# Feed-forward input products on the centred input, with the deviation applied to their results, in three of four feed-forward stages

### What does this kernel compute?

```python
def layer_norm(x, g, b):
    xc = x - jnp.mean(x, -1, keepdims=True)
    var = jnp.mean(xc * xc, -1, keepdims=True)
    return xc * lax.rsqrt(var + LN_EPS) * g + b

def modulate(x, m, slot):
    return x * (1.0 + m[:, :, 3 * slot + 1]) + m[:, :, 3 * slot]

def swiglu_ffn(h, w_in, w_out):            # w_in 1024 x 5632, w_out 2816 x 1024
    a = h @ w_in
    return (jax.nn.silu(a[..., D_FF:]) * a[..., :D_FF]) @ w_out

for l in range(2):
    m = (silu(cond) @ w_mod[l] + b_mod[l]).reshape(..., 9, 1024)
    x = layer_norm(ALPHA * x + 0.5 * m[:, :, 2] * swiglu_ffn(modulate(x, m, 0), ...), ...)
    x = layer_norm(ALPHA * x + m[:, :, 5] * mixer(modulate(x, m, 1)), ...)   # l = 0 convolution, l = 1 DeltaNet
    x = layer_norm(ALPHA * x + 0.5 * m[:, :, 8] * swiglu_ffn(modulate(x, m, 2), ...), ...)
```

### What was edited?

In stages 2, 3 and 5 (`LATE`) the products take the centred input scaled by the modulation, without the reciprocal deviation and the shift. The shift enters as two more columns of the input (one for each group of tokens), so that a product is 386 columns wide, and its result carries the shift's product at its end. When a product is done, VectorE multiplies it by the reciprocal deviation; SiLU takes the shift's product as its bias, and the gated step adds the other one and multiplies, in one instruction for each group of tokens. Squares and variance are computed while the first products run. The normalised input, which the residual needs, is made in the first pass of the loop. GpSimd makes the low parts of the input there, in place of VectorE. In the loop the weights' two halves are raised and lowered between the steps of the gated product. The remaining hunks give the tiles of the input 386 columns in all stages, make the selector of the modulation sums smaller (`sum_w`) and replace one semaphore by another.

```diff
@@ -18,6 +18,8 @@
 NT = T // P
+TW = T + 2
+LATE = (2, 3, 5)
 GW = 64
...
@@ -73,15 +75,15 @@
         with ExitStack() as region:
-            h_hi = sb("h_hi", [P, KC, T], F32R, region)
-            h_lo = sb("h_lo", [P, KC, T], F32R, region)
+            h_hi = sb("h_hi", [P, KC, TW], F32R, region)
+            h_lo = sb("h_lo", [P, KC, TW], F32R, region)
         with ExitStack() as region:
             odd_inv = sb("odd_inv", [P, 2, NT, P], F32, region)
             odd_inv_t = sb("odd_inv_t", [P, 2, NT, P], F32, region)
             odd_qk_decay = sb("odd_qk_decay", [P, 2, NT, P], F32, region)
             odd_q_decay = sb("odd_q_decay", [P, 2, T], F32, region)
             odd_k_head = sb("odd_k_head", [P, T], F32, region)
-        sb("h_place", [P, 2 * KC, T])
+        sb("h_place", [P, 2 * KC, TW])
         h_full = sb("h_full", [P, 4, T])
...
@@ -647,6 +653,21 @@
                     pool.tensor_tensor(squares_at[a], squares_at[a], squares_at[b], ALU.add).then_inc(sum_g, 1)
+
+            def lower_centred(s):
+                norm = norm_of(s)
+                for o in range(KC):
+                    pool.wait_ge(h_hi_ready, KC * (s + 1) + o + 1)
+                    if o == 0:
+                        pool.tensor_tensor(h_lo[:, :, T:TW], h_shift[:, :, :], h_hi[:, :, T:TW].bitcast(F32), ALU.subtract)
+                    pool.wait_ge(h_ready, KC * (s + 1) + o + 1)
+                    pool.tensor_tensor(h_lo[:, o, 0:T], h_full[:, o % 4], h_hi[:, o, 0:T].bitcast(F32), ALU.subtract).then_inc(h_lo_ready, 1)
+                    if o in (3, 5, 7):
+                        j = o // 2
+                        pool.wait_ge(squared, KC * norm + o + 1)
+                        if j > 1:
+                            pool.wait_ge(sum_g, 3 * norm + j - 1)
+                        pool.tensor_tensor(square[:, 1], square[:, 1], square[:, 3], ALU.add).then_inc(sum_g, 1)
             def conv_on_pool():
...
@@ -794,6 +818,27 @@
                 act.activation(rstd[:, :], var_ps[:, 0:T], ACT.Sqrt, bias=eps[:, :]).then_inc(dev_ready, 1)
+
+            def centred_norm(s):
+                norm = norm_of(s)
+                act.wait_ge(folded, 3 * s + 3)
+                act.activation(h_hi[:, :, T:TW], h_shift[:, :, :], ACT.Copy)
+                for o in range(KC):
+                    act.wait_ge(centred, KC * norm + o + 1)
+                    for g, a, b in GROUPS:
+                        last = act.activation(h_hi[:, o, a:b], r[:, o, a:b], ACT.Copy, scale=h_scale[:, o, g:g + 1])
+                    last.then_inc(h_hi_ready, 1)
+                    if o >= 4:
+                        act.wait_ge((sum_v, sum_g)[o % 2], 3 * norm + o // 2 - 1)
+                    act.activation(square[:, o if o < 2 else 2 + o % 2], r[:, o], ACT.Square).then_inc(squared, 1)
+                act.wait_ge(var_added, norm + 1)
+                act.activation(rstd[:, :], var_ps[:, 0:T], ACT.Sqrt, bias=eps[:, :]).then_inc(dev_ready, 1)
+
+            def store_x(s, o):
+                act.wait_ge(normed, KC * s + o + 1)
+                n = (s // 3 * 3 + s % 3) * KC + o
+                act.activation(x[:, o], r[:, o], ACT.Identity, scale=params[:, COL_LNG + n:COL_LNG + n + 1],
+                               bias=params[:, COL_LNB + n:COL_LNB + n + 1]).then_inc(x_ready, 1)
             def delta_on_scalar(u0):
...
@@ -980,14 +1025,30 @@
                     f0 = FC * ffns[s]
-                    with act.Fori(0, FC // 2) as i:
+                    def in_pair(i, done=()):
                         for q in range(2):
-                            act.wait_ge(unit_used, u0 + 4 * i + 2 * q + 2)
-                            act.activation(silu_g[:, q], bank[2 + q][:, 0:T], ACT.Silu).then_inc(silu_ready, 1)
+                            if s in LATE:
+                                upper_w(u0 + 4 * i + 2 * q + RING, 2 * q, i + (u0 // RING + 2))
+                                act.wait_ge(scaled, 2 * g0 + 4 * i + 2 * q + 1)
+                                for g, a, b in GROUPS:
+                                    last = act.activation(silu_g[:, q, a:b], silu_g[:, q, a:b], ACT.Silu, bias=shift_g[:, q, g:g + 1])
+                                last.then_inc(silu_ready, 1)
+                                upper_w(u0 + 4 * i + 2 * q + 1 + RING, 2 * q + 1, i + (u0 // RING + 2))
+                            else:
+                                act.wait_ge(unit_used, u0 + 4 * i + 2 * q + 2)
+                                act.activation(silu_g[:, q], bank[2 + q][:, 0:T], ACT.Silu).then_inc(silu_ready, 1)
                             act.wait_ge(act_ready, f0 + 2 * i + q + 2)
                             act.activation(act_hi[:, ds(2 * i + q, 1)], act_full[:, ds(q, 1)], ACT.Copy).then_inc(act_hi_ready, 1)
-                            for j in range(2):
+                            for j in range(0 if s in LATE else 2):
                                 upper_w(u0 + 4 * i + 2 * q + j + RING, 2 * q + j, i + (u0 // RING + 2))
+                            for o in done[4 * q:4 * q + 4]:
+                                store_x(s - 1, o)
+
+                    g0 = FC * late_before(s)
+                    if s in LATE:
+                        in_pair(0, range(KC))
+                    with act.Fori(int(s in LATE), FC // 2) as i:
+                        in_pair(i)
                     if s == stages - 1:
...
@@ -1169,6 +1233,35 @@
                     meanwhile()
+                dve.wait_ge(dev_ready, norm + 1)
+                dve.reciprocal(rstd[:, :], rstd[:, :]).then_inc(rstd_ready, 1)
+                dve.wait_ge(rstd_ready, norm + 1)
+
+            def centred_norm(s):
+
+                norm = norm_of(s)
+                fold(s)
+                dve.wait_ge(folded, 3 * s + 3)
+                dve.wait_ge(mean_ready, s + 1)
+
+                def add_squares(j):
+                    dve.wait_ge(squared, KC * norm + 2 * j + 1)
+                    if j > 1:
+                        dve.wait_ge(sum_v, 3 * norm + j - 1)
+                    dve.tensor_tensor(square[:, 0], square[:, 0], square[:, 2], ALU.add).then_inc(sum_v, 1)
+
+                for o in range(KC):
+                    dve.tensor_tensor(r[:, o], r[:, o], mean_ps[:, 0:T], ALU.subtract).then_inc(centred, 1)
+                    if o >= 4:
+                        dve.wait_ge(h_lo_ready, KC * (s + 1) + o - 3)
+                    dve.wait_ge(centred, KC * norm + o + 1)
+                    for g, a, b in GROUPS:
+                        last = dve.tensor_scalar(h_full[:, o % 4, a:b], r[:, o, a:b], h_scale[:, o, g:g + 1], None, ALU.mult)
+                    last.then_inc(h_ready, 1)
+                    if o in (4, 6):
+                        add_squares(o // 2 - 1)
+                add_squares(3)
+                lower_w(UNIT0[s] + UNITS[s] - 1 + RING, (UNIT0[s] + UNITS[s] - 1) % RING)
                 dve.wait_ge(dev_ready, norm + 1)
...
@@ -1558,29 +1651,50 @@
                 if is_ffn[s]:
-                    f0 = FC * ffns[s]
-                    def in_pair(pair, taken=(), group=None, half=0):
+                    f0, g0 = FC * ffns[s], FC * late_before(s)
+                    def in_pair(pair, taken=(), group=None, half=0, centred=()):
                         for q in range(2):
                             if group is not None:
                                 for k in IN_SLICES[half + q]:
                                     gather_slice(group, k)
                                 if half + q == 5:
                                     copy_mod(group)
-                            if q:
+                            if q and s not in LATE:
                                 for g in taken:
                                     store_mod(g)
-                            dve.wait_ge(silu_ready, f0 + 2 * pair + q + 1)
-                            dve.tensor_tensor(act_full[:, q], silu_g[:, q], bank[q][:, 0:T], ALU.mult).then_inc(act_ready, 1)
+                            if s in LATE:
+                                dve.wait_ge(unit_used, u0 + 4 * pair + 2 * q + 2)
+                                dve.tensor_copy(shift_g[:, q], bank[2 + q][:, T:TW])
+                                dve.tensor_tensor(silu_g[:, q], bank[2 + q][:, 0:T], rstd[:, :], ALU.mult).then_inc(scaled, 1)
+                                dve.tensor_copy(shift_u[:, q], bank[q][:, T:TW])
+                                dve.tensor_tensor(act_full[:, q], bank[q][:, 0:T], rstd[:, :], ALU.mult).then_inc(scaled, 1)
+                                lower_w(u0 + 4 * pair + 2 * q + RING, 2 * q)
+                                dve.wait_ge(scaled, 2 * g0 + 4 * pair + 2 * q + 2)
+                                dve.wait_ge(silu_ready, f0 + 2 * pair + q + 1)
+                                for g, a, b in GROUPS:
+                                    last = dve.scalar_tensor_tensor(act_full[:, q, a:b], act_full[:, q, a:b], shift_u[:, q, g:g + 1],
```

(96 more changed lines are left out.)

### What did one profiled run look like?

The page is one execution under the profiler, slowest core; times in us unless marked ns, Lnnn a source line. Parts: engine busy times, 40 slices in busy tenths (PEclk is TensorE's granted clock), DMA queues, the critical chain, the costliest instruction groups (busy, mean ns, idle before and its releaser), DMA issues.

```text
span 1814.8 us, 28312 instructions
## 1 busy us (share of the span) xinstructions
PE 1742.4 (96%) x10641; PEld 1662.0 (92%) x10641; DVE 1239.2 (68%) x1914; ACT 796.1 (44%) x1305; POOL 321.0 (18%) x299
## 2 busy tenths in 40 slices
PE   5999999998999999999999999999999999999997
PEld 3999999798789999998999998999988978999996
DVE  3777777899577776877778678778455557444434
ACT  1333332788654444226444325556533335444321
POOL 1100011488320000111000014444221031000000
PEclk8999999999999999999999999999999999999998
DMA  8666677242136665763767674343100032444541
GB/s 296 197 204 203 183 219 210 59 142 68 61 102 193 197 205 164 234 201 104 213 205 209 185 211 117 94 104 105 30 15 12 13 96 65 129 130 118 161 123 50
DMA packets 370271, 255.49 MB, mean 141 GB/s; under 512 B 9747, under 2 KB 350339, under 8 KB 370179
## 3 DMA queue, kind: packets, MB, share of 16 engines
q1 hardware_dynamic: 369392, 253.94, 47.1%
q10 hardware_dynamic: 787, 0.32, 0.1%
HBM read 251.60 MB, written 2.62 MB: 140 GB/s over the span
## 4 chain that ended last, share of the span: by engine, by line
PE 82%; DVE 7%; POOL 4%; ACT 3%; issue 2%; SPq 1%; DMA 0%; POOLq 0%; DVEq 0%; ACTq 0%
PE bank L1717 24%; PE bank L1719 23%; PE bank L1718 23%; POOL conv L660 4%; PE bank L1947 2%; SPq L514 1%; PE bank L1959 1%; PE bank L1748 1%; ACT diag L1032 1%; DVE rstd L1173 1%; DVE r L1163 1%; DVE w_lo L1104 1%; PE bank L1928 1%; DVE h_full L1169 1%; PE bank L1794 1%
## 5 line engine op out<-in xcount | busy, mean ns | idle before, releaser
L1717 PE MATMUL bank<-h_hi,w_hi 128*128 128x384 f32 x1920 | 650.4, 339 | 11.0 <-POOL h_lo L641 3.0
L1719 PE MATMUL bank<-h_hi,w_lo 128*128 128x384 f32 x1920 | 643.4, 335 | 0.0
L1718 PE MATMUL bank<-h_lo,w_hi 128*128 128x384 f32 x1920 | 643.1, 335 | 0.0
L778 ACT ACTIVATE w_hi<-w_raw 128x1024 fp32r<-128x1024 f32 x336 | 344.5, 1051 | 322.7 <-PE bank L1719 303.0
L1104 DVE TENSOR_TENSOR w_lo<-w_raw,w_hi 128x1024 fp32r<-128x1024 f32 x308 | 386.3, 1278 | 128.6 <-ACT w_hi L778 127.1
L1717 PEld LDWEIGHTS bank<-h_hi,w_hi 128*128 128x128 f32 x1920 | 361.5, 188 | 24.7 <-issue 12.7
L1718 PEld LDWEIGHTS bank<-h_lo,w_hi 128*128 128x128 f32 x1920 | 361.8, 188 | 0.3
L1719 PEld LDWEIGHTS bank<-h_hi,w_lo 128*128 128x128 f32 x1920 | 361.4, 188 | 0.0
L1115 DVE SCALAR_TENSOR_TENSOR mod_raw<-mod_raw,cond 128x1024 f32<-128x1024 f32 x210 | 264.6, 1301 | 1.3 <-DMA mod_raw<-in_w_mod 0.3
L1717 PE MATMUL bank<-act_hi,w_hi 128*128 128x384 f32 x704 | 237.9, 338 | 0.0
L1719 PE MATMUL bank<-act_hi,w_lo 128*128 128x384 f32 x704 | 236.7, 336 | 0.0
(11 more groups left out here) (358 smaller groups left out, 1809.3 us busy)
## 6 DMA issues: line engine op xcount, KB each, us to landing
w_raw<-in_ffn_w_in SPq DMA_DIRECT2D x176, 512.0 KB, 4.6
mod_raw<-in_w_mod SPq DMA_DIRECT2D x132, 512.0 KB, 4.4
w_raw<-in_ffn_w_out SPq DMA_DIRECT2D x64, 448.0 KB, 4.1
w_raw<-in_ffn_w_out SPq DMA_DIRECT2D x32, 512.0 KB, 4.6
w_raw<-in_dn_w_in SPq DMA_DIRECT2D x32, 512.0 KB, 4.0
w_raw<-in_cv_w SPq DMA_DIRECT2D x24, 512.0 KB, 4.0
mod_early<-in_w_mod SPq DMA_DIRECT2D x12, 512.0 KB, 9.7
w_raw<-in_dn_w_out SPq DMA_DIRECT2D x8, 512.0 KB, 4.4
```

The source lines that it names most:

```text
L778: act.activation(w_hi[:, slot], w_raw[:, slot], ACT.Copy).then_inc(w_hi_ready, 1)
L1717: pe.matmul(ps, w_hi[:, w_slot, k], a_hi, start=start, stop=False)
L1718: pe.matmul(ps, w_hi[:, w_slot, k], a_lo, start=False, stop=False)
L1719: return pe.matmul(ps, w_lo[:, w_slot, k], a_hi, start=False, stop=stop)
```

### How long did it take before?

| | |
|---|---|
| median of 3 runs | 1816.36 us (1815.57 to 1816.51) |
| profiled execution, its own time | 1816.48 us |
| its span in the trace | 1814.8 us, mean granted clock 0.989 |
| TensorE busy, matmuls | 1742.4 us (96%) |
| VectorE busy | 1239.2 us (68%) |
| ScalarE busy | 796.1 us (44%) |
| GpSimd busy | 321.0 us (18%) |
| DMA moved | 255.49 MB |

### What was predicted before the run?

TensorE, busy 96% of the span, was taken as the bound, so only its waits could be won: 1816.4 - 15 (stage starts) + 3 (wider products) + 16 (VectorE and late normalisation) = 1820 us, range 1804 to 1833.

### Faster or slower?

New time over old: 1.0024, so close to no change.

| | before | after |
|---|---|---|
| median | 1816.36 us (11 runs, 1814.71 to 1817.58) | 1820.60 us (11 runs, 1817.58 to 1823.95) |
| after over before | | 1.0024, 95% interval 1.0016 to 1.0033 |
| profiled execution, its own time | 1816.48 us | 1823.95 us, the longest of the 11 |
| its span in the trace | 1814.8 us | 1822.2 us |
| TensorE busy | 1742.4 us (96%) | 1744.9 us (96%) |

The change made the kernel slower by 0.24%. First, the start of a stage. These are the products with the high weights in the entry into stage 2 of the changed kernel (operation, count, durations in ns, first and last start).

The account below looks back on a forecast made before the run.

Parts of the forecast that it names:

- its largest loss: Loops and late normalisation of stages 2 and 3: VectorE, given more work, would be full and cost 16 us.
- another that it took for small: Products of stages 2, 3 and 5: two more columns in each of 3168 products would cost 3 us.
- the late normalisation: Normalised input made in the loop's first pass: 2 us lost in each of stages 2 and 3.
- The heavy half pairs: Stages 2 and 3: half pairs with two slices, three of each six, need 10.3 us of VectorE for 8.4 of products.
- The gain at the start of a stage: Entry into stages 2, 3 and 5: products start ten microseconds sooner, the next pair near 841, not 846.35; 5 us each, 15 in all.

Follow-up runs that it names:

- run 3168: Not a follow-up run: "run" is a verb here, and 3168 is the number of 386-column products in stages 2, 3 and 5 of the changed kernel.

### Why was the prediction right in its time and wrong in its reason?

The prediction of 1820 us, slower by a little, met the 1820.6 measured, and that is luck: of its largest loss three quarters do not exist, another that it took for small has that place, and a third was not foreseen.

- **The main cause is the width of the products.** Three stages run 3168 products of 386 columns, and each takes 3.75 ns more than one of 384 did, from start to start (177.1 and 173.4). The prediction charged the columns by their share, 0.5%, 3 us; it is 2.2%, some 12 us, of which the traces show 10.7 after the first four units of the stages: this is the term that was mis-sized. Widening the old kernel's products to 386 columns, with nothing else changed, gave the same pace (567 products in 100 us against 579) and 1.0048 of its time. With the two columns taken out of the changed kernel, and the pitch of 386 with them, the pace was 579 again and the time 0.9991 of the kernel before (0.9982 to 1.0001), no longer slower. The two columns also put the rows 386 columns apart, and that alone, in the old kernel with products of 384, cost 2.0 ns a product and 1.0050 of its time. To the wide products it adds nothing (177.1 ns at either pitch), so that the width by itself is enough for the whole loss of pace; but what would stay with the new pitch and the old width was not measured in the changed kernel.
- **The step that failed: VectorE.** The prediction said that VectorE, with 1.7 us more in each half pair, would be full in stages 2 and 3 and cost 16 us, 12 of them in the loops and 4 by the late normalisation. The work was estimated nearly well (it is busy 89.3 of 100 us in stage 3, where it was 76.1), but TensorE never waits for it in those loops of the changed kernel: there it is VectorE that waits, 6.6 us in 50. Cutting its work there to 66.0 of 100 us changed neither the count of products (586 and 587) nor, beyond its interval, the time (1.0034 and 1.0024 of the kernel before). The heavy half pairs, those with two slices of modulation rows, were added up as if nothing lay between them; in the trace they follow each other on VectorE at 9.4 us (predicted 10.3) against TensorE's 8.5, and after three of them the waits of the light ones (3.9 and 2.8 us) show that it has caught up. Only with the faster products of the kernel without the shift columns did one such wait, of 1.8 us, appear.
- **The gain at the start of a stage** was to be 5 us in each of three: products 10 us sooner, the fifth unit near 25 us after the centring. Products did start 9.5 us sooner in stages 2 and 5, and the fifth unit stood 4.4 us earlier there: right. In stage 3 only 0.9 was left, because TensorE turns a modulation row ahead of the fifth unit, and VectorE copies that row out only after four normalisations: TensorE waits 5.9 us. So the late normalisation does cost something, here and not in the loops. The diff shows this order; the prediction did not follow it. In all 9.7 and not 15.
- **Not foreseen: the clock.** The kernel before filled the norm with filler matmuls, and the products behind them all ran at 2.4 GHz. After the change it waits for the first gated step and lowered weight (in stage 3 also for the modulation row) with no fillers, 3.5 us from one product's start to the next and 6.6 in stage 3, and the next 10 to 16 products ran at 1.2 GHz: 5.8 us in the profiled execution. With fillers put in the wait the granted clock was 1.00 at all three places. The Trainium skill's "TensorE: Matmul & The Clock Gate", in the section "HAM oscillation — how this bites in real kernels", warns that idle gaps between groups of matmuls bring the slow clock back; the trace agrees (a granted clock of 0.50 behind a gap of 3.46 us). The clock did not fall behind every such wait: the changed kernel and its three variants that keep the wait show it twelve times, and after three of them (stage 2 with VectorE relieved and with the shift columns left out, stage 5 with rows 1600 bytes apart) the products ran at full speed. That would fit the spread of 1817.6 to 1824.0 over the runs, but only one execution of each kernel was profiled.

So the predicted 1816.4 - 15 + 3 + 16 was, in the three stages of the profiled execution, -9.7 for the starts, +10.7 for the wide products, +5.8 for the clock and +0.8 of smaller gaps: +7.6. That execution was the longest of the 11; the median lies only 4.2 above the kernel before. In the other stages the new pitch slows the input products too (175.4 ns and not 173.4): stages 0, 1 and 4 together took 2.2 us more (by the ends of the means, 0.7, 0.9 and 0.6). The output products, which stay 384 columns wide, won about as much back (173.4 ns and not 174.7, 2.9 us); no run tells why.

Why 386 columns cost 3.7 ns and not 0.8 stays open. Two things are ruled out as the only cause: rows whose distance is no multiple of 64 bytes (rows 1600 bytes apart left 176.4 ns) and the pitch of 386 (with the pitch of 384 the wide products took 177.1). "SBUF — State Buffer" of the Trainium skill, under its specifications, gives lines of 16 bytes and a penalty for crossing into a new one; with rows 1600 bytes apart, as with 1536, every row lies alike to such lines, and the products were still slow, so row starts alone do not explain it by that rule either. Products of another width than 384 and 386 were not tried, nor whether the weight loads have a part in it (one for each product, 188 ns long, and in stage 5 busy for all of the 100 us in both kernels).

### What carries over to other kernels?

Where TensorE sets the time, count products by the number done in a fixed stretch, and price a wider operand by a run of the old kernel with only the width changed: two columns on 384 cost 2%, more than all that the reordering won. When work is moved off the path between two stages, ask what TensorE does in the wait that is left, and which of the orders written for the old path (a copy, a transpose) now stand ahead of the new one. An engine that is 90% busy need not be the one that is waited for; its idle time before the first step of each round tells which.

### What did the runs show of the hardware?

- Input products of 384 columns took 173.4 ns from start to start with rows 1536 bytes apart, 175.4 with 1544 and 175.1 with 1600; those of 386 columns 177.1, 177.1 and 176.4.
- "TensorE: Matmul & The Clock Gate" of the Trainium skill, under the back-to-back issue gap, gives N / 2.4 ns and 2.5 more for an isolated warm matmul, which for 384 columns would be an estimate of 162.5 ns; the section adds that weight loads between the matmuls change the spacing. The products here, each with a weight load of its own, took 173.4 ns, and 3.7 more for two columns where that rule has 0.8.
- The output products, 384 wide with rows 1536 bytes apart in every kernel, took from 173.3 to 175.6 ns in different kernels; what moved them was not found.
- A filler of 128 float32 columns counts as two matmuls, 6.25 us for 28 of them.
